# A hybrid streaming encoder on one core: passage between layers, attention set-up and head order changed together

### What does this kernel compute?

```python
for l in range(DEPTH):                      # DEPTH = 2
    h = rmsnorm(xp, g_pre_mix[l])           # xp: 1024 prompt frames x 1024; xs: 32 sample frames, same weights
    qm, km, vm, om, ig, lf, qn, qr, ckv, kr = project_inputs(h, pos_p, w_in[l], ...)   # h @ w_in, then
    # q = rmsnorm(cq) @ w_uq -> 8 heads x (64 + 32 rotary); ckv = rmsnorm(ckv); kr = rope(kr)
    (C, n, m), hcell = mlstm_prompt(qm, km, vm, ig, lf)      # 8 heads, chunks of 64
    kn, v = expand_kv(ckv, w_ukv[l])                         # ckv @ w_ukv -> 8 heads x (64 + 64)
    attn = mla_prompt_attention(qn, qr, kn, kr, v)           # softmax(q k) v, block-causal
    xp = residual_update(xp, mlstm_output(...), attn, w_out[l], ...)
    ...                                     # the same for the sample, with a cache of 1024 latent rows
def residual_update(x, h_m, attn, w_out, g_post_mix, g_pre_ffn, w_ffn_in, w_ffn_out, g_post_ffn):
    x = x + rmsnorm(jnp.concatenate([h_m, attn], axis=-1) @ w_out, g_post_mix)
    h = rmsnorm(x, g_pre_ffn)
    gate, up = jnp.split(h @ w_ffn_in, 2, axis=-1)
    return x + rmsnorm((jax.nn.silu(gate) * up) @ w_ffn_out, g_post_ffn)
```

### What does the change do?

In the passage, ScalarE instead of GpSimd makes the high part of the next layer's first key slab; the reload of the residual's groups 1 and 2 is issued after the squares of group 0; VectorE does one more sum before the residual. In the set-up, the 48 matmuls of 32 columns for the sample's queries become 12 of 512 columns with the sample latent as the weights, whose rows ScalarE copies and TensorE turns; the first keys are made in two halves by rank, so that the first needs less of the latent; the stores move to another queue. In the heads, the turning of the maxima goes between the two halves of the next query projection, the maxima are written in two halves, and key copies are ordered anew. All drains of TensorE in the layer loop become signals of matmuls.

```diff
 # TensorE: sample q of the set-up
-                        w, x = slice(k * SLAB + h * P, k * SLAB + (h + 1) * P), slice(k * T + SEQ, k * T + T)
-                        mm = three(bank(2, DEC, off=h * DEC), SH[:, w], SL[:, w], CQH[:, x], CQL[:, x], k == 0, k == 1)
...
+                for n in range(2):
+                    for k in range(2):
+                        t, w = slice(k * T + SEQ, k * T + T), slice(k * SLAB + n * BANK, k * SLAB + (n + 1) * BANK)
+                        out = bank((2, 7)[n], BANK, (0, DEC))
+                        pe.matmul(out, CQH[:, t], SH[:, w], start=k == 0, stop=False)
+                        pe.matmul(out, CQL[:, t], SH[:, w], start=False, stop=False)
+                        mm = pe.matmul(out, CQH[:, t], SL[:, w], start=False, stop=k == 1)
+                    mm.then_inc(sq_rows, 1)
...
-                pe.wait_ge(lat_ready, l * 4 + 4)
+                pe.wait_ge(lat_ready, l * 4 + 3)
...
-                k_pair(0, rows_between)
+                first_keys(0)
+                pe.wait_ge(sq_rows_taken, (l + 1) * 2)
+                for h in range(HEADS):
+                    mm = pe.transpose(bank(2, DEC, off=h * DEC), QROW[:, h * P:(h + 1) * P], IDN[64:96, 64:96])
+                mm.then_inc(sq_proj, 1)
+                pe.wait_ge(wuk_taken, l + 1)
+                latent_rows(0, 1, 2)
+                pe.wait_ge(lat_ready, l * 4 + 4)
+                first_keys(1)
+                latent_rows(3, 4, 5)
+                latent_rows(6, 7, 8)
...
+                def first_keys(k):
+
+                    for n in range(2):
+                        w, x = slice(k * SLAB, k * SLAB + P), slice(k * T + n * BANK, k * T + (n + 1) * BANK)
+                        mm = three(bank(n, BANK), WKH[:, w], WKL[:, w], CKH[:, x], CKL[:, x], k == 0, k == 1)
+                    if k:
+                        mm.then_inc(k_proj, 1)
 # ScalarE: sample rows; the four stores of latent rows go to SyncE's queue
+                def sample_rows(n):
+
+                    act.wait_ge(sq_rows, l * 2 + n + 1)
+                    act.activation(QROW[:, n * BANK:(n + 1) * BANK], bank((2, 7)[n], BANK, (0, DEC)), ACT.Copy).then_inc(sq_rows_taken, 1)
...
-                act.dma_start(o["new_ckv_prompt"][one, 0, :, :].rearrange("l (c t) e -> t (l c) e", t=P), rows[:, :, 0:RANK]).then_inc(nat_stored, 16)
...
 # TensorE: heads
+                    if b == 0 or b == NHALF:
+                        pe.wait_ge(m_ready, 2 * hd + (1 if b == 0 else 2))
                     if b == 0:
-                        pe.wait_ge(m_ready, hd + 1)
...
-                    first = 5 if n % 2 and n > 1 else 6
+                    first = 7 if n == 1 else 5 if n % 2 else 6
...
-                    if n < HEADS - 1:
-                        pe.wait_ge(smax_taken, (l * HEADS + n + 1) * NM)
-                        turn_max(n, 2)
                     if n + 1 < HEADS:
-                        q_head(n + 1)
+                        q_head(n + 1, lambda: turn_max(n, 2))
 # ScalarE: heads
-                        if n < HEADS and b == (2 if n % 2 and n > 1 else 4):
+                        if b == 4 and (n % 2 == 0 or n == 1) and n < HEADS:
                             k_hi_part(n)
+                        if b == NB - 1 and h % 2 and h + 2 < HEADS:
+                            k_hi_part(h + 2)
 # VectorE: heads; the rows of the maximum in two halves
-                    dve.tensor_tensor(by(QH[h % 2][96:112], 8), bank(b, P, (0, 16)).unsqueeze(1).broadcast_to([16, 8, P]),
-                                      DM[:, :].unsqueeze(2).broadcast_to([16, 8, P]), ALU.mult).then_inc(m_ready, 1)
+                    for e in range(2):
+                        dve.tensor_tensor(by(QH[h % 2][96:112, e * BANK:(e + 1) * BANK], 4), bank(b, P, (0, 16)).unsqueeze(1).broadcast_to([16, 4, P]),
+                                          DM[:, 4 * e:4 * e + 4].unsqueeze(2).broadcast_to([16, 4, P]), ALU.mult).then_inc(m_ready, 1)
 # passage between layers. GpSimd:
-                pool.wait_ge(raw_landed[1], (l * RAW_PLAIN + RAW_PAIRS[1] + 1) * 16)
-                pool.wait_ge(ff_ready, l * 5)
+                pool.wait_ge(key_hi, l)
                 raw = RAW[:, SLAB:2 * SLAB]
-                pool.tensor_tensor(KEYH[:, :], raw, ONES[:, 0:1].broadcast_to([P, SLAB]), ALU.mult)
-                pool.drain()
                 pool.tensor_tensor(KEYL[:, :], raw, KEYH[:, :], ALU.subtract).then_inc(slab_ready[1], 1)
 # ScalarE:
-                for n in range(2):
-                    act.dma_start(rows(X[:, :], n), rows(f_spill, n)).then_inc(f_back[n], 16)
+                act.dma_start(rows(X[:, :], 0), rows(f_spill, 0)).then_inc(f_back[0], 16)
...
                 for m in range(KT):
                     sum_square(0, m)
+                act.dma_start(rows(X[:, :], 1), rows(f_spill, 1)).then_inc(f_back[1], 16)
+                if l < LAYERS - 1:
+                    act.wait_ge(raw_landed[1], ((l + 1) * RAW_PLAIN + RAW_PAIRS[1] + 1) * 16)
+                    act.wait_ge(ff_ready, (l + 1) * 5)
+                    act.activation(KEYH[:, :], RAW[:, SLAB:2 * SLAB], ACT.Copy).then_inc(key_hi, 1)
 # VectorE:
-                for m in range(5):
+                early = 6 if l < LAYERS - 1 else 5
+                for m in range(early):
                     add_sum(1, m)
                 new_x(l, y, 0, 0)
-                for m in range(5, KT):
+                for m in range(early, KT):
                     add_sum(1, m)
 # drains of TensorE (one place of four; elsewhere likewise)
-                pe.drain().then_inc(slab_free[3], 1)
-                pe.drain().then_inc(slab_free[4], 1)
-                new_x_squares(z, 1, 0, 3)
+                new_x_squares(z, 1, 0, 3, (3, 4))
```

More of the change, by code:

```diff
@@ L304, in encoder_step @@
         WUKT = home("w_uk_turned", SSCOL, 2048)[0:64, :]
+        QROW = home("sample_q_rows", SSCOL, SLAB)[64:96, :]
         PR = [SS[:, 0:BANK], SS[:, BANK:2 * BANK], RS[:, 0:BANK], RS[:, BANK:2 * BANK]]
@@ L309, in encoder_step @@
         first_loaded, gain_loaded, gain_turned = sem("first_loaded_then_f_back0"), sem("gain_loaded_then_f_back1"), sem("gain_turned_then_y_done")
-        first_hi = sem("first_hi_then_unit_hi")
+        first_hi, key_hi = sem("first_hi_then_unit_hi"), sem("key_slab_hi_ready")
         raw_landed = [sem("raw_landed0"), sem("raw_landed1")]
@@ L356, in encoder_step @@
         qa_ready = sem("sample_qa_ready")
+        sq_rows, sq_rows_taken = sem("sample_q_rows"), sem("sample_q_rows_taken")
         ss_scores, ss_max, ss_exp, ss_probs = sem("sample_scores"), sem("sample_max"), sem("sample_exp"), sem("sample_probs")
@@ L478, in _ @@
                     slab(l, k, RAW_UKV[k], w_ukv[one, :, k, :].rearrange("l p c -> (l p) c"))
+                sp.wait_ge(nat_staged, (l + 1) * CH)
+                rows = NAT[:, 0:(CH - 1) * 288].rearrange("p (c e) -> p c e", c=CH - 1)
+                last = (CH - 1) * 288
+                sp.dma_start(o["new_ckv_prompt"][one, 0, :, :].rearrange("l (c t) e -> t (l c) e", t=P), rows[:, :, 0:RANK]).then_inc(nat_stored, 16)
+                sp.dma_start(o["new_krope_prompt"][one, 0, :, :].rearrange("l (c t) e -> t (l c) e", t=P), rows[:, :, RANK:288]).then_inc(nat_stored, 16)
+                sp.dma_start(o["new_ckv_sample"][one, 0, :, :].rearrange("l t c -> (l t) c"), NAT[0:DEC, last:last + RANK]).then_inc(nat_stored, 16)
+                sp.dma_start(o["new_krope_sample"][one, 0, :, :].rearrange("l t c -> (l t) c"), NAT[0:DEC, last + RANK:last + 288]).then_inc(nat_stored, 16)
                 with sp.Fori(0, KT // 2) as m:
@@ L634, in _ @@
                         else:
-                            pool.wait_ge(lat_ready, l * 4 + 4)
+                            pool.wait_ge(lat_ready, l * 4 + 3)
                             pool.tensor_tensor(hi, raw, ONES[:, 0:1].unsqueeze(2).broadcast_to([P, HEADS, HD]), ALU.mult)
@@ L684, in _ @@
                     lo_parts(h)
-                pool.wait_ge(m_ready, (l + 1) * HEADS)
+                pool.wait_ge(m_ready, (l + 1) * HEADS * 2)
                 plain_split(l, 0, RAW_OUT[0], 2, 0, SLAB_OUT[0])
-                pool.wait_ge(mix_ready, l * KT + KT - 2)
+                pool.wait_ge(mix_ready, l * KT + KT - 3)
                 plain_split(l, 1, RAW_OUT[1], 1, 1, SLAB_OUT[1])
@@ L802, in product, with new_x_squares @@
                 return mm
-            def new_x_squares(z, n, j0=0, j1=KT // 2):
+            def new_x_squares(z, n, j0=0, j1=KT // 2, gives=()):
                 for j in range(j0, j1):
@@ L811, in new_x_squares @@
                         mm = pe.matmul(bank(7, TG), ONES[:, :], part(SQX, k, n), start=k == 0, stop=k == KT - 1)
+                        if k < len(gives):
+                            mm.then_inc(slab_free[gives[k]], 1)
                 if j1 == KT // 2:
@@ L983, in _ @@
                 keep_busy(7, 6)
-                first_pair(2, 0, 0, 1, ())
+                first_pair(2, 0, 0, 1, (0, 1))
```

(86 more changed lines are left out.)

14 lines of the change are left out of this document (removed).

### What did one profiled run look like?

One profiled execution on the slowest core, in us unless ns is written; L12 is line 12 of the kernel. 1 busy time (PEld: TensorE's weight loads), 2 busy tenths in 40 slices (PEclk: granted clock), 3 DMA queues, 4 the chain that ended last, 5 costly groups with the idle time before them and its releaser, 6 DMA issues.

```text
span 2866.4 us, 45591 instructions
## 1 busy us (share of the span) xinstructions
PE 2814.0 (98%) x16937; PEld 2637.2 (92%) x16937; DVE 1614.8 (56%) x2157; ACT 995.4 (35%) x1930; POOL 1485.2 (52%) x1189
## 2 busy tenths in 40 slices
PE   8999999999999999999899999999999999999998
PEld 7999977788999999999799999776989999999997
DVE  7533346645765556555794334365467555655567
ACT  4222334433233333333342224345241333333334
POOL 2222233233378888887522223422414888888782
PEclk9999999999999999999999999999999999999999
DMA  5221210021211111111322212100321111111113
GB/s 172 47 46 32 39 32 1 1 98 45 98 38 51 51 51 44 59 44 44 111 90 55 32 32 39 32 1 8 106 82 45 45 59 44 55 48 44 51 52 136
DMA packets 208445, 154.77 MB, mean 54 GB/s; under 512 B 37736, under 2 KB 191992, under 8 KB 207552
## 3 DMA queue, kind: packets, MB, share of 16 engines
q1 hardware_dynamic: 191184, 111.16, 14.7%
q10 hardware_dynamic: 17136, 41.89, 3.8%
HBM read 128.43 MB, written 24.59 MB: 53 GB/s over the span
## 4 chain that ended last, share of the span: by engine, by line
PE 34%; issue 24%; POOLq 24%; POOL 13%; DVE 3%; ACT 1%; DVEq 1%; DMA 0%; ACTq 0%
PE acc L787 7%; PE acc L791 7%; PE acc L790 7%; POOL slab_lo L703 5%; POOLq L720 3%; POOLq L715 3%; POOLq L710 3%; POOL slab_raw L721 2%; POOLq L724 2%; POOLq L730 2%; POOLq L733 2%; POOLq L727 2%; POOL small_lo L703 2%; POOLq L666 1%; POOLq L669 1%
## 5 line engine op out<-in xcount | busy, mean ns | idle before, releaser
L703 POOL TENSOR_TENSOR slab_lo<-slab_raw,slab_hi 128x512 fp32r<-128x512 f32 (+1 forms) x376 | 414.9, 1112 | 98.0 <-ACT slab_hi L1984 62.7
L559 POOL TENSOR_TENSOR slab_hi<-slab_raw,ones 128x1024 fp32r<-128x1024 f32 x63 | 124.4, 1974 | 640.5 <-PE acc L787 402.1
L787 PE MATMUL acc<-act_hi,slab_hi 128*128 128x352 f32 x1296 | 425.4, 328 | 2.6 <-ACT work L1961 1.5
L791 PE MATMUL acc<-act_lo,slab_hi 128*128 128x352 f32 x1296 | 416.8, 322 | 0.0
L790 PE MATMUL acc<-act_hi,slab_lo 128*128 128x352 f32 x1296 | 415.9, 321 | 0.0
L1984 ACT ACTIVATE slab_hi<-slab_raw 128x512 fp32r<-128x512 f32 (+1 forms) x372 | 193.9, 545 | 393.1 <-DMA slab_raw<-in_w_ffn_in 161.0
L1351 PE MATMUL acc<-act_hi,slab_hi 128*128 128x352 f32 x992 | 322.1, 325 | 0.9 <-ACT small_lo_f L2016 0.5
L1354 PE MATMUL acc<-act_hi,slab_lo 128*128 128x352 f32 x992 | 318.2, 321 | 0.0
L1355 PE MATMUL acc<-act_lo,slab_hi 128*128 128x352 f32 x992 | 317.7, 320 | 0.0
L2769 DVE TENSOR_TENSOR branch<-acc,branch 128x704 f32<-128x704 f32 x288 | 256.9, 892 | 88.2 <-PE acc L1419 74.0
L703 POOL TENSOR_TENSOR small_lo<-slab_raw,small_hi 128x256 fp32r<-128x256 f32 (+1 forms) x224 | 218.5, 979 | 112.4 <-ACT small_hi L1984 78.6
(11 more groups left out here) (514 smaller groups left out, 7190.0 us busy)
## 6 DMA issues: line engine op xcount, KB each, us to landing
slab_raw<-in_w_ffn_in SPq DMA_DIRECT2D x152, 256.0 KB, 2.9
slab_raw<-in_w_in SPq DMA_DIRECT2D x40, 512.0 KB, 3.8
slab_raw<-in_w_ffn_out SPq DMA_DIRECT2D x80, 256.0 KB, 2.5
x_spill<-residual ACTq DMA_DIRECT2D x2, 4224.0 KB, 11.5
residual<-x_spill ACTq DMA_DIRECT2D x2, 4224.0 KB, 12.5
f_spill<-residual ACTq DMA_DIRECT2D x2, 4224.0 KB, 12.4
slab_raw<-in_w_out SPq DMA_DIRECT2D x16, 512.0 KB, 4.0
slab_raw<-in_w_ffn_in SPq DMA_DIRECT2D x12, 512.0 KB, 3.7
```

The costliest lines, as they stand in the source:

```text
L559: pool.tensor_tensor(hi, raw, ONES[:, 0:1].broadcast_to([P, SLAB]), ALU.mult)
L703: pool.tensor_tensor(lo, QUAD[q][:, c0:c1], hi, ALU.subtract).then_inc(unit_ready, 1)
L787: mm = pe.matmul(out, wh, HH[:, x], start=k == 0, stop=False)
L791: mm = pe.matmul(out, wh, HL[:, x], start=False, stop=k == KT - 1)
```

### How long did it take before?

| what | value |
|---|---|
| median of 3 runs | 2870.48 us (2870.26 to 2875.82) |
| the profiled execution | 2868.21 us, span 2866.4 us |
| PE (TensorE matmul) busy | 2814.0 us, 98% of the span |
| PEld, DVE, ACT, POOL busy | 2637.2, 1614.8, 995.4, 1485.2 us |
| mean granted TensorE clock | 0.995 |
| granted clock, 1410 to 1430 us; 1820 to 1840; 1840 to 1860 | 0.83; 0.91; 0.91 |
| PE busy in the same three stretches of 20 us | 14.51; 18.58; 18.20 us |
| start to start of 128x512 matmuls in a row, 1782 to 1783 us | 0.23 us |

### What was expected?

TensorE, busy 2814.0 of 2866.4 us, was taken as the bound; passage 4.5, set-up 3.3, heads 4 and drains 1.5 us sum to 13.3 us, thus 2857 us, range 2847 to 2866.

### Faster or slower?

New time over old: 0.9898, so faster.

The changed kernel takes 2844.36 us (median of 6 runs, 2840.3 to 2848.12) against 2874.85 us of the kernel before beside it (6 runs, 2870.26 to 2880.63): a ratio of 0.9898, 95% interval 0.9888 to 0.9909. The profiled executions (2868.21 us before, 2844.76 us after) are only 23.5 us apart, because the one before was faster than all six of its runs.

What follows compares the result with a forecast made beforehand.

Steps and rivals of the forecast that it cites:

- Heads: Between the heads of both layers: half of TensorE's waits and a little clock go, 4 us.
- The step that failed: Heads: half of the waits (3.1 us queries, 1.8 us keys, about 4 us maxima and other small causes) counted as gain.
- Set-up: Attention set-up: 2.3 us in both layers from the sample queries and 1 us from waits for the latent, 3.3 us.
- The sum's term for the sample queries: Set-up: sample queries with turned weights take 5.4 us of TensorE instead of 6.55, 1.1 us saved per layer.
- the granted clock of 0.91: Second layer: clock of 0.91 over 40 us, put to the heads; a little of it counted within their 4 us.
- Passage: FFN's end to next layer: 3 to 4 us of wait and 1 us of clock gained, together 4.5 us.
- the gain products were held back by GpSimd's key split: Passage: VectorE's four gain products take 5.74 us beside the split, 2.07 without, delaying sums TensorE awaits.
- still takes VectorE's time: Passage: the key slab's low part on GpSimd falls earlier, over sums with slack, but still costs VectorE time there.
- The term for the wait: Passage: of TensorE's 5.49 us wait for VectorE's sums, 3 to 4 us go.
- the 1 us counted: Passage: clock of 0.83 over 20 us costs about 3.4 us, of which 1 us comes back.
- Drains: TensorE's dropped drains: ten or so at 0.1 to 0.2 us each, 1.5 us.
- The way to the other side: ScalarE stops at the key slab, row copies stall the set-up: about 5 us lost, 2876 us; slower by over 0.2%: 0.04.

### Why was the prediction wrong in size?

The direction was right, and most mechanisms were; the time was 12.6 us lower than forecast and outside the range. The main causes of the gain of about 29 us are the waits between the heads, 12.1 us with their refills, and the clock of TensorE at the attention set-up, about 8 us; the passage between the layers adds 6.2 us. Two steps failed: only half of the heads' waits was counted, and the set-up's clock was put at nothing.

- **Heads: 4 us forecast, 12.1 us measured.** With the heads' part alone the kernel took 2860.48 us against 2872.56 (ratio 0.9955, 0.9938 to 0.9971), and the eight heads of a layer take 158.6 us where they took 164.6. The step that failed took half of the idle time of the records as the gain. In fact all waits for the parts of queries and keys went: the idle time in the heads fell from 5.9 to 1.6 us per layer, 8.7 us in both. And a wait costs more than it shows, 3.4 us more in both layers: in the third head, where the next head's row maxima begin, the records show 0.52 us idle, while the start came 0.69 us later than in an unbroken stream; two drains with 0.48 us shown cost 0.64 us (0.87 us from start to start, where 0.23 is the step). Part of the rest is booked as busy on the matmuls behind the pause (two of them 0.50 us, where they take 0.39 us without it). One wait shows nowhere under PE: with the turned maxima moved alone, the first scores' weights waited 0.35 us for a 1.22 us write, and the kernel was no faster (ratio 0.9999, 0.9988 to 1.0011); with that write also halved the heads were 2.0 us shorter in the layer without half clock, ratio 0.9987 (0.9976 to 0.9998).

- **Set-up (first head's queries and keys, sample queries, values): 3.3 us forecast, about 10 us measured.** The sum's term for the sample queries held: 5.47 us for 6.55 us, where 5.4 was forecast. About another 0.8 us per layer comes from waits for the latent (0.7 us less idle time) and the refills behind them. Left out were 1.0 us per layer given back, because the 32 matmuls of the absorbed queries now stand in four groups among the values: at full clock the values took 14.9 us with one group and 15.9 us with four. This leaves an estimated 0.9 us per layer at full clock. What was missed is the clock: in five kernels with the old set-up its ten passes took 82.2 us on average (78.8 to 84.8), and in three traces with the new one its six took 77.2 (76.5 to 78.0), so 5.0 us per layer, of which some 4 are clock. The execution whose profile the forecast was read from had two of the shortest, 80.5 and 78.8 us; that one trace hid the cause. The forecast also counted the granted clock of 0.91 from 1820 to 1840 us to the heads; that stretch lies in the set-up, which ends at 1848.6 us.

  Putting both old stretches of small matmuls back into the changed kernel cost 6.8 us on the same chip (2852.53 against 2845.72 us), with 17 us at half clock in the first layer's set-up; the stages at full clock differ by only an estimated 0.4 us per layer. The intervals of those two ratios, 0.9909 to 0.9942 and 0.9881 to 0.9914, still touch, but the granted clock of the runs does not: 0.994 to 0.996 against 0.998 in each.

  Two stretches of 32-column matmuls share the loss. With the 32 of the absorbed queries gathered among the values, the clock was at half there in 13 of 14 passes, and the values took 16.9 us on average; with them in four groups it never was in 8 passes, 15.9 us each. So the groups, which look like a loss of 1 us, gain 1 us. Among the 48 matmuls for the sample the clock fell in 6 of 14 passes, for 6.8 to 10.2 us each time, and at that place in none of the 8 passes without them. Each of the two stretches is followed by 4.1 us at half clock per pass on average, an estimated loss of 2 us. Why the clock falls in one pass and not in the next stays open.

  The Trainium skill, "TensorE: Matmul & The Clock Gate", section "What's actually happening", says that a gate in front of the array sets its clock to half or full by how busy the array has been. The trace agrees on the two levels (granted 1.00 and 0.50). But the busy time of the profile did not announce the fall: the clock fell where TensorE was booked as busy for 6.91 of 7 us, with matmuls of 32 columns at steps of 0.11 us, which became 0.21 us.

- **Passage (end of the FFN to the next layer's first products): 4.5 us forecast, 6.2 us measured.** The passage took 118.3 us on average in five kernels with the old form and 112.2 in six with the new; alone it gave 2864.91 us, ratio 0.9979 (0.9968 to 0.9991). That the gain products were held back by GpSimd's key split was right: 5.74 us became 2.07. Wrong was that the low part "still takes VectorE's time": over sums with one operand in PSUM it took none: six sums in 2.67 us, where five took 2.24 us with GpSimd idle.

  The Trainium skill, "SBUF — State Buffer", section "Who interferes with whom", says that a VectorE instruction with two SBUF inputs contends with a GpSimd instruction that reads SBUF, and one with at most one such input, outside the two-port modes, does not; the trace agrees on both, with 5.74 us against 2.07 for four products and no loss for the sums. The term for the wait held, 3 to 4 us forecast and about 3.4 us measured (5.49 us before, 2.12 us after). The clock came back for the most part, and not by the 1 us counted: all five old passages have 6.8 us at half clock, which is 3.4 us of time; of six new ones four have none and two 3.4 us, so about 2.8 us came back on average. The pieces of the passage's part (key slab, reload, the earlier sum, drains) were not run apart.

- **Drains: 1.5 us forecast.** They were not measured apart. The one place that can be read, the two drains at the end of the last query projection, gives 0.64 us per layer, so 0.32 us for a drain where 0.1 to 0.2 us were counted; it is contained in the heads' 12.1 us.

- **The way to the other side**, that ScalarE stops at the key slab, did not come: it began the slab 0.15 us after the work ahead of it, at 1399.03 us, since the slab had landed by then. The large part of the residual's reload is now issued behind the squares of the first group (at 1398.39 us), after the slab's transfer and not before it.

- **The range** went down to 2847 us, a gain of 23.5 us. It had no room for clock that is lost in one execution and not in another. On one chip the mean granted clock was 0.993 over 13 runs of the kernel before and 0.998 in four of the changed one; by an estimate from these shares, some 14 of the 29 us are time at half clock that is gone.

### What carries over to other kernels?

When TensorE is the bottleneck, read a wait from the start of one matmul to the start of the next and compare it with the step of an unbroken stream; the idle column leaves out the refill, and a wait of the weight load alone shows only under PEld. A stretch of matmuls with few columns can cost the clock of all that stands around it (here 32 matmuls of 32 columns, in 13 of 14 passes): make them wide by exchanging the roles of the operands, or scatter them between wide ones even if that costs a little at full clock. Judge by the stage's length and granted clock in several traces, since one execution may be a lucky one. Put GpSimd's work beside VectorE instructions that read PSUM, and halve a write that the next product waits for when you bring its cause nearer.

### What was not expected of the hardware?

TensorE's clock fell to half in the midst of work booked as 98% busy or more, in steps of 0.11 us that became 0.21 us. It did so at the same gathered 32 small matmuls in 13 of 14 passes, and never with the same matmuls in four groups. The same set-up code took from 78.8 to 84.8 us, nearly all of the difference by the clock. A split by GpSimd of 2.42 us left six VectorE sums from PSUM untouched, while a pair of splits had stretched four products of two SBUF operands from 2.07 to 5.74 us. Moving one turn of 128x16 earlier gained nothing until the 1.22 us write behind it was cut in two.
